# Two hybrid attention layers rewritten as one block of steps, one weight unit to a step

### What is the reference?

```python
def hybrid_layer(x, ...):
    h = rms_norm_2(x, pre_g)
    p = split_columns(h @ w_in + b_in)                  # 2048 x 6992
    o_sb  = stick_breaking_attention(sb_q, sb_k, sb_v)  # w = exp(logsig(z) + reverse cumsum), key < query
    o_nsa = native_sparse_attention(...)                # per head: compressed keys (15), selected, window; 3 softmaxes,
                                                        # q and k rotated, weighted by sigmoid(branch gates)
    log_f = jax.nn.log_sigmoid(p["fox_f"] + forget_bias)
    o_fox = forgetting_attention(q, k, v, log_f)        # causal softmax with + cum[q] - cum[k]
    o_mla = latent_attention(...)                       # two rms norms, w_uq, w_ukv, rotated 64-wide part
    mix = concat([o_sb * silu(sb_gate), o_nsa * silu(nsa_gate), o_fox * silu(fox_gate), o_mla * silu(mla_gate)])
    return x + rms_norm_2(mix @ w_out, post_g)
```

### What was edited?

- The input projection becomes 25 items of 256 to 512 columns in a new order (NSA, latent, stick-breaking, forgetting). Of them 17 are channel-major (`chan`, 2 units of 8 row tiles by 256 columns): the weights are the stationary operand, the bank receives 128 channels by 512 columns, of which the second half is added by ScalarE and VectorE. These are q, k and gates. Eight items stay token-major (`tok`, 4 units each): values, what is rotated, the latents, 258 to 512 columns wide. There are 66 units instead of 64; the bytes are the same.
- One block holds everything between the pre-norm and the post-norm, in 66 + 16 steps of one unit. In a step each engine first does the pieces of attention heads assigned to it by `score_at`, `turn_at` and `value_at`, then the side products, then its share of the unit. There are 24 head passes (12 NSA, 4 latent, 4 stick-breaking, 4 forgetting). A score goes to one PSUM bank (4), the transposes to one (5), values to one (6), side products to one (7).
- For the first query block only the first 128 keys are computed: scores, masks, exponentials, transposes and value products work on 384 columns of a head instead of 512.
- The latent mixer's expanded q and k are made channel-major directly, and the forgetting mixer's cumulative term is one small product and a rank-4 matmul. Input biases of channel-major columns are transposed once in an early stage (34 more small DMAs there).
- x is stored to DRAM at the start of a layer and read back in its output projection; its buffer holds q and k meanwhile. The weights of the compression and of the latent products lie in the buffer of y.

```diff
+HYBRID_ITEMS = (
+    Item("chan", NSA0 + 512, 256, 8), Item("tok", NSA0 + 768, 262), Item("tok", NSA0 + 1030, 262),
+    Item("tok", NSA0, 512), Item("chan", NSA0 + 1292, 256, 10), Item("chan", NSA0 + 1548, 256, 12),
+    Item("tok", MLA0, 288), Item("tok", MLA0 + 288, 288),
+    Item("chan", MLA0 + 576, 256, 14), Item("chan", MLA0 + 832, 256, 16),
+    Item("tok", SB0 + 1024, 512), Item("chan", SB0, 256, 0), Item("chan", SB0 + 512, 256, 18),
+    Item("chan", SB0 + 256, 256, 2), Item("chan", SB0 + 768, 256, 20),
+    Item("chan", SB0 + 1536, 256, 22), Item("chan", SB0 + 1792, 256, 24),
+    Item("tok", FOX0 + 1024, 258), Item("tok", FOX0 + 1282, 258),
+    Item("chan", FOX0, 256, 4), Item("chan", FOX0 + 512, 256, 26),
+    Item("chan", FOX0 + 256, 256, 6), Item("chan", FOX0 + 768, 256, 28),
+    Item("chan", FOX0 + 1540, 256, 30), Item("chan", FOX0 + 1796, 256, 32),
+)
+CHUNKS = 34
+M0, R0, F0, O0 = 18, 30, 46, 66
+OUT_ORDER = (1, 3, 0, 2)
...
-        for _, width, cgs in PARTS:
-            by_column_group(w["w_in_2"][layer][:, c0:c0 + width], 0, KT, cgs)
-            c0 += width
-        by_column_group(w["w_out_2"][layer], 0, KT, (512,) * 4)
+        for it in HYBRID_ITEMS:
+            step = KT // it.units
+            for k in range(0, KT, step):
+                units.append(rows(w["w_in_2"][layer], k, step, it.c0, it.width))
+        for pair in range(2):
+            for q in range(4):
+                for g in range(2):
+                    units.append(rows(w["w_out_2"][layer], H2 * OUT_ORDER[q], H2, (2 * pair + g) * 512, 512))
...
+class Hybrid:
...
+        for h in range(H2):
+            for b in range(3):
+                at = M0 - 1 + 3 * h + b
+                w = self.branch[:, :, 3 * h + (b + 1) % 3]
+                if b < 2:
+                    v0 = (128, 384)[b]
+                    heads.append(Head("soft", h, b == 0, False,
+                                      lambda qb, nk, h=h, b=b: [(q(nsa_q, h, qb), nsa_k[:, b, 0:nk])],
+                                      lambda kb, v0=v0: self.va[:, kb, v0:v0 + P], causal, at, at + 2, w))
+                else:
+                    heads.append(Head("cmp", h, False, True,
+                                      lambda qb, nk, h=h: [(q(nsa_q, h, qb), self.kc_t[:, :])],
+                                      lambda kb: self.comp[:, 1, :], None, at, at + 2, w))
...
+        for h in range(H2):
+            at = R0 + 11 + 2 * h
+            heads.append(Head("stick", 2 * H2 + h, True, True,
+                              lambda qb, nk, h=h: [(q(nsa_q, h, qb), nsa_k[:, h, 0:nk])],
+                              lambda kb, h=h: self.va[:, kb, h * P:(h + 1) * P], strict, at, at + 4))
...
+    def sync(self, sp):
+        c, w, layer = self.c, self.c.w, self.layer
+        sp.dma_start(self.parked_x.rearrange("(t p) d -> p t d", p=P), c.x[:, :, :]).then_inc(self.parked, 16)
...
+        for s in range(O0 + KT):
+            if s in (0, 3):
+                i = s // 3
+                src = w[("nsa_cmp_w1_k_2", "nsa_cmp_w1_v_2")[i]][layer].rearrange("(j d) m -> d j m", d=P)
+                sp.dma_start(self.w1[i], src).then_inc((self.w1_in0, self.w1_in1)[i], 16)
...
+            load_unit(c, sp, self.u0 + s + RAW)
+            if s == 15:
+                sp.wait_ge(self.product, 2)
...
+            if s == O0 + 6:
+                sp.wait_ge(self.scored, len(self.heads))
+                sp.dma_start(c.x[:, :, :], self.parked_x.rearrange("(t p) d -> p t d", p=P)).then_inc(self.restored, 16)
...
+    def tensor(self, pe):
+        c = self.c
+        for s in range(O0 + KT):
+            self.pe_heads(pe, s)
+            self.pe_jobs(pe, s)
+            self.pe_compress(pe, s)
+            if s < O0:
+                self.pe_project(pe, s)
+            else:
+                self.pe_out(pe, s - O0)
+    def pe_project(self, pe, s):
+        c = self.c
+        n = max(i for i in range(len(self.first)) if self.first[i] <= s)
+        it, q = HYBRID_ITEMS[n], s - self.first[n]
+        u = self.u0 + s
+        if q == 0 and n >= 2:
+            pe.wait_ge(self.taken, 2 * (n - 1))
+        pe.wait_ge(c.w_low, u + 1)
+        wh, wl = split_view(c, u)
+        for i in range(2):
+            bank = c.bank[2 * (n % 2) + i]
+            if it.kind == "tok":
+                for k in range(4):
+                    kt = 4 * q + k
+                    ins = three(pe, bank[:, 0:it.width], c.hh[:, kt, i * P:(i + 1) * P], c.hl[:, kt, i * P:(i + 1) * P],
+                                wh[:, k, :], wl[:, k, :], kt == 0, kt == KT - 1)
+            else:
+                for k in range(8):
+                    kt = 8 * q + k
+                    pe.matmul(bank[:, :], wh[:, k, i * P:(i + 1) * P], c.h[:, kt, :, :].rearrange("p a n -> p (a n)"),
+                              start=kt == 0, stop=False, skip_group_check=True)
+                    ins = pe.matmul(bank[:, 0:S], wl[:, k, i * P:(i + 1) * P], c.hh[:, kt, :],
+                                    start=False, stop=kt == KT - 1, skip_group_check=True)
+        ins.then_inc(c.w_used, 1)
...
+    def pe_heads(self, pe, s):
+        c = self.c
+        for it in self.heads:
...
+            if it.turn_at == s:
+                pe.wait_ge(self.weighted, it.n + 1)
+                if it.n >= 1:
+                    pe.wait_ge(self.copied, it.n)
+                bank = c.bank[5]
...
+                    for block in range(3):
+                        ins = pe.transpose(bank[:, block * P:(block + 1) * P],
+                                           self.prob[:, b, block * P:(block + 1) * P], c.ident[:, :])
+                ins.then_inc(self.turned, 1)
...
+            if it.value_at == s:
+                pe.wait_ge(self.copied, it.n + 1)
...
+                    pe.matmul(half, it.value(0), self.prob_t[:, b, 0:S], start=it.first, stop=False,
+                              skip_group_check=True)
+                    ins = pe.matmul(half[:, P:S], it.value(1), self.prob_t[:, b, 2 * P:3 * P], start=False,
+                                    stop=it.last, skip_group_check=True)
+                ins.then_inc(self.valued, 1)
...
+            if it.score_at == s:
+                projected, turned = self.inputs_of(it.head)
+                pe.wait_ge(self.taken, projected)
+                pe.wait_ge(self.jobs_taken, turned)
+                if it.n >= 1:
+                    pe.wait_ge(self.masked, it.n)
                 for qb in range(TB):
+                    at, nk = it.span(qb)
+                    pairs = it.score(qb, nk)
+                    for i, (lhs, rhs) in enumerate(pairs):
+                        ins = pe.matmul(c.bank[4][:, at:at + nk], lhs, rhs, start=i == 0, stop=i == len(pairs) - 1)
+                ins.then_inc(self.scored, 1)
...
+    def pe_compress(self, pe, s):
+        c = self.c
+        if 5 <= s < 13:
+            i = (s - 5) // 4
+            if s == 5:
+                pe.wait_ge(self.blocks, 2)
+            if (s - 5) % 4 == 0:
+                pe.wait_ge((self.w1_in0, self.w1_in1)[i], 16)
+            j0 = (s - 5) % 4 * 8
+            for j in range(j0, j0 + 8):
+                ins = pe.matmul(c.bank[5 - i][:, 0:N_CMP], self.w1[i][:, j, :], self.blk[i][:, j, :],
+                                start=j == 0, stop=j == 31)
+            if j0 == 24:
+                ins.then_inc(self.product, 1)
...
+    def scalar(self, act):
+        c = self.c
+        self.act_chain = Chain(act, self.act_own)
+        split_high(c, act, self.u0 + 1)
+        for s in range(O0 + KT):
+            n = self.item_before(s)
+            if n is not None and HYBRID_ITEMS[n].kind == "chan":
+                self.act_halves(act, s, n)
+            if s < O0 + KT - 1:
+                split_high(c, act, self.u0 + s + AHEAD)
+            self.act_jobs(act, s)
+            if n is not None and self.gate_part(n) is not None:
+                g = self.gate_part(n)
+                act.wait_ge(self.taken, 2 * (n + 1))
+                act.activation(g, g, ACT.Silu).then_inc(self.silu, 1)
+            self.act_heads(act, s)
+            self.act_other(act, s)
...
+    def act_halves(self, act, s, n):
+        c, it = self.c, HYBRID_ITEMS[n]
+        act.wait_ge(c.w_used, self.u0 + s)
+        for i in range(2):
+            act.activation(self.tmp[:, n % 2, i, :], c.bank[2 * (n % 2) + i][:, S:2 * S], ACT.Identity,
+                           bias=c.bcol[:, self.layer, it.chunk + i:it.chunk + i + 1],
+                           scale=self.scale_of(it)).then_inc(self.halved, 1)
...
+    def act_heads(self, act, s):
+        c = self.c
+        for it in self.heads:
+            if it.turn_at == s:
+                b = it.n % 2
+                if it.n >= 2:
+                    act.wait_ge(self.valued, it.n - 1)
+                act.wait_ge(self.turned, it.n + 1)
+                k, w = (N_CMP, S) if it.kind == "cmp" else (P, 384)
```

(161 more changed lines are left out.)

757 lines of the change are left out of this document (493 added, 264 removed).

### What did one profiled run look like?

How to read it: one execution, slowest core, us unless ns; L and a number is a source line. 1 busy time by engine, 2 the same in 40 slices (tenths; PEclk the granted TensorE clock), 3 DMA queues, 4 the chain that set the end, 5 groups by cost and what they waited for, 6 DMA issues and landing times. The chain is left out here.

```text
span 3713.3 us, 43898 instructions
## 1 busy us (share of the span) xinstructions
PE 3453.4 (93%) x18503; PEld 3012.2 (81%) x18503; DVE 1968.9 (53%) x2445; ACT 1587.2 (43%) x1780; POOL 0.2 (0%) x4
## 2 busy tenths in 40 slices
PE   7998999999999999999999999978889897799987
PEld 6777888888888979887888888867779776688866
DVE  5765665655644344445665665653634455444444
ACT  4544544544544333434543544544333334334432
POOL 0000000000000000000000000000000000000000
PEclk9999999999999999999999999989879998898998
DMA  5534566566654546444555555545425444353433
GB/s 198 169 114 159 189 204 196 189 206 195 198 182 150 185 147 196 154 139 158 187 189 192 187 188 192 185 155 169 157 82 168 139 147 144 113 187 105 151 106 135
DMA packets 444981, 613.45 MB, mean 165 GB/s; under 512 B 11633, under 2 KB 322999, under 8 KB 443376
## 3 DMA queue, kind: packets, MB, share of 16 engines
q1 hardware_dynamic: 441328, 604.35, 50.1%
q10 hardware_dynamic: 3456, 6.29, 0.5%
HBM read 608.45 MB, written 8.44 MB: 166 GB/s over the span
## 5 line engine op out<-in xcount | busy, mean ns | idle before, releaser
L184 DVE TENSOR_TENSOR low<-raw,high 128x2048 fp32r<-128x2048 f32 (+6 forms) x560 | 1241.7, 2220 | 1241.4 <-ACT high L176 1239.8
L176 ACT ACTIVATE high<-raw 128x2048 fp32r<-128x2048 f32 (+6 forms) x560 | 1038.5, 1858 | 1476.3 <-PE bank L203 955.4
L792 PE MATMUL bank<-h,high 128*128 128x512 f32 x2816 | 990.0, 396 | 5.9 <-PEq L384 5.9
L794 PE MATMUL bank<-h,low 128*128 128x256 f32 x2816 | 790.6, 281 | 0.0
L792 PEld LDWEIGHTS bank<-h,high 128*128 128x128 f32 x2816 | 528.9, 188 | 132.4 <-issue 6.4
L201 PE MATMUL bank<-high,h 128*128 128x512 f32 (+7 forms) x1600 | 559.6, 350 | 22.8 <-PEq L384 12.7
L203 PE MATMUL bank<-high,h 128*128 128x512 f32 (+7 forms) x1600 | 556.5, 348 | 0.0
L202 PE MATMUL bank<-low,h 128*128 128x512 f32 (+7 forms) x1600 | 556.0, 348 | 0.0
L794 PEld LDWEIGHTS bank<-h,low 128*128 128x128 f32 x2816 | 532.7, 189 | 0.2
L201 PE MATMUL bank<-high,y_high 128*128 128x512 f32 x1280 | 499.9, 391 | 8.7 <-PEq L870 8.7
L202 PE MATMUL bank<-low,y_high 128*128 128x512 f32 x1280 | 499.3, 390 | 0.0
(11 more groups left out here) (240 smaller groups left out, 2453.5 us busy)
## 6 DMA issues: line engine op xcount, KB each, us to landing
raw<-in_w_up SPq DMA_DIRECT2D x176, 1024.0 KB, 5.1
raw<-in_w_down SPq DMA_DIRECT2D x88, 1024.0 KB, 5.1
raw<-in_b_w_qkv SPq DMA_DIRECT2D x72, 1024.0 KB, 5.0
raw<-in_w_in SPq DMA_DIRECT2D x32, 1024.0 KB, 5.0
raw<-in_w_out SPq DMA_DIRECT2D x32, 1024.0 KB, 5.0
raw<-in_w_in SPq DMA_DIRECT2D x32, 820.0 KB, 4.5
raw<-in_a_w_qkv SPq DMA_DIRECT2D x24, 1024.0 KB, 5.1
raw<-in_b_w_o SPq DMA_DIRECT2D x24, 1024.0 KB, 5.1
```

The costliest lines, as they stand in the source:

```text
L176: act.activation(c.high[u % SPLIT][:, 0:n], c.raw[u % RAW][:, 0:n], ACT.Copy).then_inc(c.w_high, 1)
L184: dve.tensor_tensor(c.low[u % RAW][:, 0:n], c.raw[u % RAW][:, 0:n], c.high[u % SPLIT][:, 0:n].bitcast(F32), ALU.subtract).then_inc(c.w_low, 1)
L792: pe.matmul(bank[:, :], wh[:, k, m * P:(m + 1) * P], c.h[:, kt, :, :].rearrange("p a n -> p (a n)"), start=kt == 0, stop=False, skip_group ...
L794: ins = pe.matmul(bank[:, 0:S], wl[:, k, m * P:(m + 1) * P], c.hh[:, kt, :], start=False, stop=kt == 15, skip_group_check=True)
```

### How long did it take before?

| what | before |
|---|---|
| median of 3 runs | 3714.45 us (3713.51 to 3718.5) |
| the profiled execution, its own time | 3715.19 us |
| its span in the trace | 3713.3 us |
| mean granted TensorE clock | 0.959 of full |
| TensorE matmul busy | 3453.4 us (93%) |
| VectorE busy | 1968.9 us (53%) |
| ScalarE busy | 1587.2 us (43%) |
| read and written in DRAM | 608.45 MB and 8.44 MB, 166 GB/s over the span |
| weight units of the hybrid layers before the output projection | 64 per layer |

### Did it help?

Change in run time: -5.4%.

The changed kernel takes 3514.33 us (median of 4 runs, 3512.53 to 3516.94), the kernel before beside it 3714.55 us (3713.51 to 3718.5): a ratio of 0.946, 95% interval 0.9443 to 0.9476, or 200 us less. The profiled execution has a span of 3511.5 us.

What follows compares the result with a forecast made beforehand. TensorE was taken as the bound: 397 us projections, 80 us attention and side products, 31 us norms and 6 us waits make 514 us a layer, 102 less; twice that, 204 us, gives 3510 us, range 3465 to 3580 us.

Steps and rivals of the forecast that it cites:

- the one bound: Whole layer: after the change everything but the norms is one stream on TensorE, a layer taking 514 us instead of 616.
- VectorE and ScalarE fit in: Stream of a hybrid layer: VectorE's 292 us and ScalarE's 236 us of work per layer fit into 480 us.
- the projections at 397 us per layer: Input and output projection of a hybrid layer: unit times give 309 + 88 = 397 us.
- attention and small products at 80 us: Attention and side products: 131 us of TensorE before, estimated 80 us at full clock without blocks above the diagonal and most transposes.
- the norms at 31 us per layer: Norm and post-norm of a hybrid layer: 31 us, outside the TensorE stream.
- late first units and waits at 6 us: Stream of a hybrid layer: 6 us for late first units and waits within steps.
- The parked x: Layer start: x adds about 4 MB per layer to a DMA queue 43% busy, standing in front of the first units.
- The way to a slower kernel: Single banks make each of 82 steps wait some 1.6 us, 131 us per layer, about 3770 us; chance of slower 0.04.
- the four old stretches between the projections: Old layer: stretches of 36, 68, 24 and 47 us, TensorE busy 131 of 175 us, clock partly 0.61 to 0.87, no weights multiplied.

### Why was the prediction right?

The forecast was 3510 us, the measured time 3514.3 us. The main cause of the 200 us is the overlap: attention heads and small products no longer stand in stages of their own, in which TensorE waited and ran at a lower clock. Moving only the head pieces of the changed kernel into steps without weight units cost 148 us (3662 us), moving only the compression and the latent products in the same way cost 83 us (3598 us), and computing the blocks above the diagonal again cost 26 us (3540 us). These are not shares of the 200 us, as their sum is 256 us: with all three undone, the new form takes 3764.5 us, 50 us more than the old kernel.

- The forecast said that TensorE would be the one bound. That held. Between the norms of the changed first layer it waited for 4.2 us of 482.5, and the extra blocks cost their own TensorE time, 25.6 us against 25 estimated. VectorE and ScalarE fit in, as forecast: they are busy for 257 and 237 of these 482.5 us.
- It put the projections at 397 us per layer, 309 us for the input and 88 us for the output. The trace of the changed kernel bears that out as far as it can be read: a unit of the output projection takes 5.44 us, and a unit of 288 columns takes 3.20 us where no head pass runs beside it. By such unit times the projections take about 394 us.
- It put attention and small products at 80 us beside the projections, at full clock, in place of 131 us busy in 175 us, and gave no sum for the 80. That was a little low. The block takes 482.5 us; less the 394 us of projections and 4 us of waits, it leaves about 84 us. The clock was 1.00 after the first microseconds, as assumed.
- It put the norms at 31 us per layer. They take 13.1 + 16.2 = 29.3 us.
- It put late first units and waits at 6 us. There are 4.2 us of waits. The parked x did delay the first weights (ScalarE waited up to 7.5 us for a unit), but in the 48 us in which this happened TensorE was busy for 47.7 us. The sum was 514 us for a layer; the two layers took 511.8 and 511.4 us. The small errors of the terms went both ways. The layers together became 204 us shorter; the whole kernel 200 to 202 us, since its earlier part took some 2 us more in this execution.
- The way to a slower kernel that it named, 1.6 us of waiting in each of 82 steps through the single banks, did not occur: there were 0.05 us per step. A head's score, weights, transpose and values lie in different steps, so that each hand-over has a unit's 3 to 5.7 us of slack. Single banks are a candidate for the 50 us by which the new form without overlap and omission is slower than the old kernel, but no run separates them from the rest of that form.
- One reading was wrong without harm to the sum: it said that no weights are multiplied in the four old stretches between the projections. No streamed weight units are, but the compression and the latent products multiply weights of their own there, in the 68 us and the 47 us stretch.

What the prediction did not separate is how much of the gain is clock. It called for 131 us busy to become 80 us "at full clock, without the blocks above the diagonal and most transposes", as one estimate. The runs split it. Of the 102.6 us per layer, 50.0 us are idle time of TensorE. Some 13 us are the omitted blocks: left out of the old kernel alone they shortened its first hybrid layer by 12.7 us (the second by 17.5 us), computed again in the new one they lengthened it by 13.9 us. The other 40 us are busy time too, and most of it is what matmuls lost at the lower clock. Moving heads and small products apart brought back 35.4 us and 25.9 us of busy time with the very same instructions, at mean granted clocks of 0.57 to 0.78, a mixture of 1.2 GHz (0.5) and 2.4 GHz (1.0). Adding matmuls that nobody reads to the steps of the heads brought their clock back to 1.00, and TensorE's busy time without the added matmuls fell from 522 us to about 491 us.

An estimate from the traces gives the clock's size in the old kernel. In stretches of 2 us, TensorE's busy time multiplied by (1 - granted clock) adds up to 37 us in the old first hybrid layer and to 4.5 us in the new one, so about 33 us of the 102.6 us are clock. (The same sum gives 34 us for the heads apart, where busy time grew by 35.4 us, and 25 us for the small products apart, where it grew by 25.9 us.) That leaves about 7 us for everything else that changed.

On this the Trainium skill, TensorE: Matmul & The Clock Gate, section "Why this matters for your kernels", advises against long idle gaps of TensorE between bursts of matmuls, as they bring its clock down. The traces agree only in part. The stream with its 4.2 us of waits had a clock of 1.00, and the stick-breaking group in steps of its own, with waits of up to 7.2 us, had 0.67. But the latent heads' group had 0.62 with no wait above 1.1 us, and the compression in steps of its own 0.58 while TensorE was busy for 26.1 of 28 us: here the clock was low without long gaps. The Trainium skill, Perfetto Trace Analysis, section "Optimization Strategy", says that performance may be improved by interleaving regimes whose most-contended engines differ. That is what the change does, and undoing it cost 148 and 83 us in this case's runs.

Not shown by a run: what the channel-major form of q, k and gates is worth by itself. In the trace its unit takes as long as the FFN's, 5.66 us against about 5.44 us for a token-major unit of 512 columns, which holds as many weights. That makes some 7 us more for 34 units. In return the layer has 92 fewer transposes into the other layout (115 to 23), which at about 0.11 us each are some 10 us. By this estimate the form is worth close to nothing on TensorE.

### What carries over to other kernels?

When small chained work stands in stages between dense streams, its price in this kernel was the waits plus the lower clock at which its own matmuls, and the first of the next stage, ran. Count both, the second from the granted clock of those stretches. Spread such a chain over steps of the dense stream so that each hand-over has a whole step of slack: here one buffer per hand-over was then enough (4.2 us of waits in 482.5 us), and the work cost only its own time on the engine that sets the pace. Work that the bound engine can leave out is worth its own time wherever it stands, here some 13 us per layer, 24 to 26 us in all, in either form.

### What did the runs show of the hardware that was not expected?

A busy TensorE did not keep its clock. With the compression in steps of its own, 64 products of 15 columns with a fresh 128x128 float32 weight each, TensorE was busy for 26.1 of 28 us and its mean granted clock was 0.58; it fell from 1.00 to 0.50 while TensorE was busy throughout, and 16 such instructions took 3.57 us there against 1.85 us between wide matmuls at a clock of 1.00. The lower clock also reached into the next stage: after the old kernel's stick-breaking stage (clock 0.61) the first 14 matmuls of 452 columns started about 0.38 us apart, the following ones 0.20 us. And DMA at the start of a layer ran at 315 GB/s for 48 us (0.98 busy) beside a TensorE that went on working, where the whole span has 177 GB/s.
